# Two sequences through a hybrid encoder: in step, or one stage apart

### What does this kernel compute?

```python
def encoder_layer(x, ...):
    h = rms_norm(x, norm_mix_g)
    proj = h @ w_in
    ...
    attn = axial_gqa_attention(...)      # 8 heads, 2 key heads, softmax
    gla = gla_mixer(...)                 # 4 heads, decayed state, both directions
    mls = mlstm_mixer(...)               # 4 heads, both directions
    mixed = jnp.concatenate([attn, gla, mls], axis=-1)
    x = x + mixed @ w_out
    u = centred_dwconv(rms_norm(x, norm_ffn_g) @ w_up, conv_w, conv_b)
    gate, val = jnp.split(u, 2, axis=-1)
    return x + (jax.nn.silu(gate) * val) @ w_down

x = x_prompt, x_sample: for l in range(2): x = encoder_layer(x, ...)
```

### What does the change do?

The work is cut into four runs, one per layer and sequence: run n is sequence n modulo 2. While TensorE does the feed-forward matmuls of run n, the head groups of run n+1 are worked off in places between them: each engine's code is a generator, and after each piece of the feed-forward part every engine takes one step of the head groups. There are 172 places in a feed-forward part and 106 steps in one run's head groups. Only the head groups of run 0 stand alone, and the feed-forward part of run 3. Weights are loaded and split once per run (388 units of 512 KB, before 194), and GpSimd computes the low parts. The head groups work with four of the eight PSUM banks, the feed-forward part with the other four; score and exponential buffers go from three to two.

```diff
+def weight_units():
+    units = [(0, "in", u) for u in range(N_IN)]
+    for n in range(N_RUN):
+        late = [(n - 1, "d", FT - 2), (n - 1, "d", FT - 1)] if n else []
+        units += [(n, "out", 0), (n, "out", 1)] + late + [(n, "out", o) for o in range(2, KT)]
+        if n + 1 < N_RUN:
+            units += [(n + 1, "in", u) for u in range(N_IN)]
+        for j in range(0, FT, 2):
+            units += [(n, "g", j), (n, "v", j)]
+            if j:
+                units += [(n, "d", j - 2), (n, "d", j - 1)]
+            units += [(n, "g", j + 1), (n, "v", j + 1)]
+    return units + [(N_RUN - 1, "d", FT - 2), (N_RUN - 1, "d", FT - 1)]
...
-                def ffn_lo(kind, j):
-                    dve.wait_ge(f_hi[kind], j + 1)
-                    dve.tensor_tensor(wlo[:, kind, :, :], raw[:, kind, :].rearrange("p (k c) -> p k c", k=KT),
-                                      whi[:, kind, :, :].bitcast(F32), ALU.subtract).then_inc(f_lo[kind], 1)
...
+        @block.gpsimd
+        def _(pool):
+            for u in range(len(UNITS)):
+                pool.wait_ge(hi_ready, u + 1)
+                pool.tensor_tensor(wlo[:, u % SPLIT, :, :], raw[:, u % RAW, :].rearrange("p (k c) -> p k c", k=KT),
+                                   whi[:, u % SPLIT, :, :].bitcast(F32), ALU.subtract).then_inc(lo_ready, 1)
...
+            def up(n, kind, j):
+                s = n % NSEQ
+                u = PLACE[n, kind, j]
+                pe.wait_ge(lo_ready, u + 1)
+                if j >= 1:
+                    pe.wait_ge({"g": g_conv, "v": v_conv}[kind], n * FT + j)
+                k = 0
+                for cut in UP_CUTS:
+                    while k < cut:
+                        mm = passes3(ps[:, "gv".index(kind), :], weights(u % SPLIT, k),
+                                     (hh[s][:, k, :], hl[s][:, k, :]), k == 0, k == KT - 1)
+                        k += 1
+                    if k == KT:
+                        mm.then_inc(up_psum[kind], 1)
+                    yield
+            def down(n, pair):
+                slots = [PLACE[n, "d", 2 * pair + i] % SPLIT for i in range(2)]
+                pe.wait_ge(lo_ready, PLACE[n, "d", 2 * pair + 1] + 1)
+                pe.wait_ge(actl_ready, n * FT + 2 * pair + 2)
+                for o in range(KT):
+                    done = pair * KT + o
+                    if done >= 2:
+                        pe.wait_ge(d_added, n * NP * KT + done - 1)
+                    for i in range(2):
+                        mm = passes3(ps[:, 2 + o % 2, :], weights(slots[i], o), (acth[:, i, :], actl[:, i, :]),
+                                     i == 0, i == 1)
+                    mm.then_inc(d_psum, 1)
+                    if o % 2:
+                        yield
+            def feed_forward(n):
+                pe.wait_ge(h_ready, (norm_ffn(n) + 1) * KT)
+                if n + 1 < N_RUN:
+                    pe.wait_ge(act_evac, (n + 2) * E_ACT)
+                    pe.wait_ge(dve_evac, (n + 2) * E_DVE)
+                else:
+                    pe.wait_ge(o_added, (n + 1) * KT)
+                for pair in range(NP):
+                    yield from up(n, "g", 2 * pair)
+                    yield from up(n, "v", 2 * pair)
+                    if pair:
+                        yield from down(n, pair - 1)
+                    yield from up(n, "g", 2 * pair + 1)
+                    yield from up(n, "v", 2 * pair + 1)
...
+                for i in range(N_ATT + 3):
+                    if i < N_ATT:
+                        h, qt = divmod(i, SB)
+                        if i == 0:
+                            pe.wait_ge(qkT_act, 2 * (n + 1) * SB)
+                            pe.wait_ge(qkT_dve, (n + 1) * SB)
+                        if i >= 2:
+                            pe.wait_ge(prob_ready, b0 + i - 1)
+                        q = qs[:, h, qt * P:(qt + 1) * P]
+                        pe.matmul(ps[:, 4 + i % 2, :], q, ks[:, 1, h // 4, :], start=True, stop=False)
+                        pe.matmul(ps[:, 4 + i % 2, :], q, ks[:, 0, h // 4, :], start=False,
...
+                    yield
...
+            def head_groups(n):
+                yield from attention(n)
+                yield from linear_attention(n)
+                yield from mlstm(n)
+                yield from gather(n)
+            project_in(0, lambda e: None)
+            for _ in head_groups(0):
+                pass
+            for n in range(N_RUN):
+                for o in range(KT):
+                    project_out(n, o)
+                    if o == 1 and n:
+                        for _ in down(n - 1, NP - 1):
+                            pass
+                    if n + 1 < N_RUN:
+                        if o == 3:
+                            sum_squares(norm_in(n + 1))
+                        elif o == 4:
+                            spread(norm_in(n + 1))
+                if n + 1 < N_RUN:
+                    def norm_between(e):
+                        if e == 3:
+                            sum_squares(norm_ffn(n))
+                        elif e == 6:
+                            spread(norm_ffn(n))
+                    project_in(n + 1, norm_between)
+                    others = head_groups(n + 1)
+                    for _ in feed_forward(n):
+                        next(others, None)
+                    for _ in others:
+                        pass
+                else:
+                    sum_squares(norm_ffn(n))
+                    spread(norm_ffn(n))
+                    for _ in feed_forward(n):
+                        pass
+                    for _ in down(n, NP - 1):
+                        pass
...
+            def split_until(u):
+                while split[0] < min(u, len(UNITS)):
+                    n = split[0]
+                    act.wait_ge(raw_full[n % RAW], 16 * (n // RAW + 1))
+                    if n >= SPLIT:
+                        act.wait_ge(*unit_used(n - SPLIT))
+                    act.activation(whi[:, n % SPLIT, :, :], raw[:, n % RAW, :].rearrange("p (k c) -> p k c", k=KT),
+                                   ACT.Copy).then_inc(hi_ready, 1)
+                    split[0] += 1
+            def split_after(*unit):
+                split_until(PLACE[unit] + SPLIT + 1)
...
+                for pair in range(NP):
+                    j = 2 * pair
+                    if pair:
+                        conv_v(j - 1)
+                    yield
+                    if pair:
+                        product(j - 1)
+                    yield
+                    if pair:
+                        low_part(j - 1)
+                    yield
+                    conv_g(j)
+                    yield
+                    yield
+                    yield
+                    conv_v(j)
+                    if pair:
+                        add_down(n, pair - 1, 0)
+                        add_down(n, pair - 1, 1)
+                        yield
+                        product(j)
+                        add_down(n, pair - 1, 2)
+                        add_down(n, pair - 1, 3)
+                        yield
+                        add_down(n, pair - 1, 4)
+                        add_down(n, pair - 1, 5)
+                        yield
+                        add_down(n, pair - 1, 6)
+                        add_down(n, pair - 1, 7)
+                        yield
+                        low_part(j)
+                    else:
+                        product(j)
+                        low_part(j)
+                    yield
+                    yield
+                    yield
+                    conv_g(j + 1)
+                    yield
+                    yield
+                    yield
```

More of the change, by code:

```diff
@@ L47 @@
 FT = DFF // P
[L48 to L52, removed]
+NP = FT // 2
 CH = 32
@@ L83, with norm_in, norm_ffn @@
 NVEC = 24
+N_ATT = AH * SB
+GATE_STEPS = 8
+KV_HALF = NCH // 2
+ML_PERIOD = 6
+ML_STEPS = 9
+UP_CUTS = (3, 6, 8)
+def norm_in(n):
+    return 0 if n == 0 else 2 * n - 1
+def norm_ffn(n):
+    return 2 * n + 2 if n < N_RUN - 1 else 2 * n + 1
+def weight_units():
[11 more added lines that the diff above has]
+    return units + [(N_RUN - 1, "d", FT - 2), (N_RUN - 1, "d", FT - 1)]
+UNITS = weight_units()
+PLACE = {u: i for i, u in enumerate(UNITS)}
 def build(nc, x_in, w_units, w_ffn, vecs, w2p, qkg, convp, rope, gmask, chunkmask, lmask, sel,
@@ new lines, in _ @@
+            load_unit(2)
+            for dst, src in ((gam, gmask), (cmask, chunkmask), (mmask, lmask)):
+                sp.dma_start(dst[:], src).then_inc(consts_loaded, 16)
+            for l in range(DEPTH):
+                sp.dma_start(convs[:, l, :, :], convp[l]).then_inc(consts_loaded, 16)
+            sp.dma_start(x[1][:], x_in[:, :, SEQ:T]).then_inc(x1_loaded, 16)
+            for u in range(3, len(UNITS)):
+                load_unit(u)
+                n, kind, i = UNITS[u]
+                if kind == "out" and i == 3 and n >= 1:
+                    store_x(n - 1)
```

(318 more changed lines are left out.)

2034 lines of the change are left out of this document (902 added, 1132 removed).

### Where does the old version spend its time?

How to read it: one execution, slowest core, us unless ns; L and a number is a source line. 1 busy time by engine, 2 the same in 40 slices (tenths; PEclk the granted TensorE clock), 3 DMA queues, 4 the chain that set the end, 5 groups by cost and what they waited for, 6 DMA issues and landing times.

```text
span 3279.8 us, 41387 instructions
## 1 busy us (share of the span) xinstructions
PE 2919.6 (89%) x16292; PEld 2435.9 (74%) x16292; DVE 1914.4 (58%) x2737; ACT 939.7 (29%) x1457; POOL 0.2 (0%) x4
## 2 busy tenths in 40 slices
PE   6999878778799999999889988797697999999997
PEld 6987766567688787878679867665676878788785
DVE  5532775664466666576646236756635675666666
ACT  3112641343222222222221145414323222222222
POOL 0000000000000000000000000000000000000000
PEclk9999985579899999999989999755698999999998
DMA  4110000002011111111121100000020111111111
GB/s 170 50 48 17 1 1 1 7 1 104 13 58 38 57 39 41 55 38 58 58 76 39 53 9 1 1 1 7 1 104 33 39 39 57 38 58 38 54 42 58
DMA packets 35624, 131.55 MB, mean 40 GB/s; under 512 B 4196, under 2 KB 5732, under 8 KB 35244
## 3 DMA queue, kind: packets, MB, share of 16 engines
q1 hardware_dynamic: 35500, 129.82, 11.3%
HBM read 117.22 MB, written 12.58 MB: 40 GB/s over the span
## 4 chain that ended last, share of the span: by engine, by line
PE 82%; DVE 10%; issue 4%; ACT 3%; DMA 1%; SPq 0%; DVEq 0%; ACTq 0%; PEldq 0%
PE ps L433 22%; PE ps L435 22%; PE ps L434 21%; PE ps L695 3%; PE ps L551 3%; PE ps L614 2%; PE ps L620 1%; DVE x L1630 1%; PE ps L582 1%; PE ps L540 1%; DVE sqsum L1120 1%; PE ps L678 1%; PE ps L529 1%; PE ps L679 1%; PE ps L530 1%
## 5 line engine op out<-in xcount | busy, mean ns | idle before, releaser
L433 PE MATMUL ps<-hh,wlo 128*128 128x512 f32 x1952 | 769.5, 394 | 61.0 <-PE ps L435 38.3
L435 PE MATMUL ps<-hh,whi 128*128 128x512 f32 x1952 | 762.0, 390 | 0.0
L434 PE MATMUL ps<-hl,whi 128*128 128x512 f32 x1952 | 761.6, 390 | 0.0
L1630 DVE TENSOR_TENSOR x<-x,ps 128x512 f32<-128x512 f32 x704 | 482.4, 688 | 284.9 <-PE ps L435 284.7
L433 PEld LDWEIGHTS ps<-hh,wlo 128*128 128x128 f32 x1952 | 367.3, 188 | 170.5 <-issue 94.0
L435 PEld LDWEIGHTS ps<-hh,whi 128*128 128x128 f32 x1952 | 367.4, 188 | 77.8
L434 PEld LDWEIGHTS ps<-hl,whi 128*128 128x128 f32 x1952 | 367.7, 188 | 73.6
L433 PE MATMUL ps<-acth,wlo 128*128 128x512 f32 x704 | 280.7, 399 | 17.0 <-DVE actl L1648 14.3
L435 PE MATMUL ps<-acth,whi 128*128 128x512 f32 x704 | 278.2, 395 | 0.0
L433 PE MATMUL ps<-whi,hl 128*128 128x256 f32 x896 | 256.6, 286 | 24.0 <-DVE wlo L1149 20.3
L434 PE MATMUL ps<-actl,whi 128*128 128x512 f32 x704 | 276.0, 392 | 0.0
(11 more groups left out here) (212 smaller groups left out, 3645.5 us busy)
## 6 DMA issues: line engine op xcount, KB each, us to landing
raw<-d_w_ffn SPq DMA_DIRECT2D x132, 512.0 KB, 4.9
raw<-d_w_units SPq DMA_DIRECT2D x62, 512.0 KB, 3.9
d_x_out<-x SPq DMA_DIRECT2D x24, 512.0 KB, 2.6
x<-d_x_out SPq DMA_DIRECT2D x2, 4096.0 KB, 13.6
x<-d_x_in SPq DMA_DIRECT2D x8, 512.0 KB, 7.8
mR<-d_sel SPq DMA_DIRECT2D x2, 400.0 KB
w2s<-d_w2p SPq DMA_DIRECT2D x2, 256.0 KB, 2.6
cmask<-d_chunkmask SPq DMA_DIRECT2D x1, 256.0 KB, 3.0
```

Source lines behind the costliest of these rows:

```text
L433: pe.matmul(out, stat[1], mov[0], start=first, stop=False)
L434: pe.matmul(out, stat[0], mov[1], start=False, stop=False)
L435: return pe.matmul(out, stat[0], mov[0], start=False, stop=last)
L1630: dve.tensor_tensor(xs, xs, ps[:, 4 + o % 2 * 2 + s, :], ALU.add).then_inc(d_done, 1)
```

### What were the times without the change?

| | |
|---|---|
| time, median of three | 3288.72 us (3281.54 to 3290.49) |
| span of the profiled execution | 3279.8 us; no time is listed for it beside its span |
| TensorE busy | 2919.6 us (89%), 16292 matmuls |
| VectorE, ScalarE, GpSimd busy | 1914.4 us, 939.7 us, 0.2 us |
| granted TensorE clock, mean | 0.907 |
| moved by DMA | 131.55 MB |

### What happened to the run time?

The kernel now needs 6.0% less time.

The changed kernel takes 3089.05 us (3081.22 to 3099.72, four runs) where the kernel before takes 3288.86 us beside it: a ratio of 0.9396, 95% interval 0.9374 to 0.9418. The profiled execution is the one of 3081.22 us, with a span of 3079.4 us.

What follows compares the result with a forecast made beforehand. TensorE was taken to bound the kernel. Start (45 us), first projection (131), first head groups alone (260), three runs (658 each) and the last (437) gave 2847 us; 130 us of stalls led to 2980 us, range 2810 to 3180.

Steps and rivals of the forecast that it cites:

- Head groups in the places cost 115 us of TensorE's work and 42 us of stalls: Between feed-forward matmuls: about 115 us full-clock work per sequence, plus 0.4 us stall at each of 318 places, 130 us together.
- Head groups alone: 260 us: First head groups, with fewer buffers and nothing beside them: 260 us.
- The other terms: Rest of the sum: 45 us for the start, 131 first input projection, 658 each for three runs, 437 for the last.
- GpSimd keeps up, off the path: Weight splits: a unit is used for 5.6 us; GpSimd keeps up at under 4.5 times VectorE's 1217 ns.
- The rival, 1.6 us of stall at every place: Late head-group steps hold up feed-forward work in in-order queues: 318 places cost 509 us, total 3356 us; slower given 0.10.

Runs made afterwards that it cites:

- run 0: Not a follow-up: first of the changed kernel's four runs, each one layer of one sequence; its head groups stand alone and take 295 us.

### Why was the prediction right, and where its terms were off?

The forecast was 2980 us with a range of 2810 to 3180, and faster; the kernel takes 3089.05 us, 6.0% less than before. The direction and the reason hold.

**The main cause: interleaving.** Three of the four runs (one layer of one sequence each) have their head groups in places between the dense feed-forward matmuls of the run before, where a run's head groups cost 168 us in place of 304 us. With the head groups put back ahead of the feed-forward part, and all else as changed, the kernel took 3492.64 us: interleaving is worth 404 us. TensorE's clock in the head groups alone averaged 0.59 to 0.65, and 0.97 to 0.98 in the shared stretches. About half of the 136 us per run is this clock (TensorE's busy time for a run falls from 217 to 145 us), the other half is waiting (idle time falls from 87 to 23 us), as the next piece of the feed-forward part fills the gaps.

**Almost three quarters of it was paid in advance.** To be interleaved, the sequences had to be taken one at a time. Before, both sequences' head groups took 455.5 and 464.5 us, 230 us per run; one sequence alone takes 295 to 311 us. Four runs alone cost 1213 us in place of 920, 293 us more. About half of that is busy time of TensorE, at mean clocks of 0.59 to 0.64 where it had 0.73 and 0.71, the rest is idle time. That one sequence has fewer steps to fill its own waits is the likely reason; fewer buffers and PSUM banks came with the same edit, and the two were not run apart. With three of the four runs interleaved the sum is 295 + 504.5 = 799.5 us, 120.5 us less than before.

**The other 80 us of the gain are the dense part.** Start, output projections, feed-forward parts, norms and tail took 1820 us before and take 1726 us now, while the input projections went from 539.5 to 554 us. The norms, of which most of one sequence now run under matmuls of the other, do not explain it by the waits on record: TensorE waited 46.5 us for their results before and 45.9 us now. What is gone are waits for VectorE's low weight parts in the feed-forward loop (20.8 us) and for the low parts of the activations (14.3 us), and 41.4 us (8.6 of them in the input projections) that the profile puts down to TensorE's own last passes. Which edit took away which is not shown.

**"Head groups in the places cost 115 us of TensorE's work and 42 us of stalls": the sum was 157, measured 168, in another mix.** Beside a feed-forward part alone (354.5 us), a shared stretch has 145 us more of TensorE's busy time and 23 us more of its idle time, 0.21 us per step where 0.4 were set. So work was put too low and stalls too high, and the two errors partly cancel. The 115 us came from two windows of the kernel before and a length of 210 us per sequence. The whole stretch there gives 350.05 x 0.73 = 256 us for two sequences, 128 us each, over 230 us; run 0 alone gives 203.93 x 0.65 = 133 us.

**"Head groups alone: 260 us": measured 295.** The prediction gave no working for what it added to the 115 us of work. Of the 295 us, 133 are work at full clock, 71 are what the low clock adds to it (mean 0.65, down to 0.50), and 91 are idle. Half of the 35 us is thus the work that was put too low.

**The other terms.** The sum was 2977 us; the profiled execution spans 3079.4, 102 us more. The head groups alone are 35 us of that. The three runs with head groups in the places took 2163 us from output projection to the end of the feed-forward part, where 2104 were forecast with stalls: 59 us, half of it from the places and half from the rest of these runs. The last run took 458 us for 437, the first input projection 138 us for 131, and the start only 25 us for 45. That the total came within 4% owes something to terms that erred in opposite ways.

**"GpSimd keeps up, off the path": it keeps up, but not for nothing.** A low part takes it 2452 ns, far below the 5.6 us for which a unit is used by the prediction's estimate, and the profile puts 4.1 us of TensorE's waiting down to it. What was not priced is that VectorE is slowed beside it: a product of two 512-column tiles in SBUF takes 1381 ns on average in place of 686, and VectorE's busy time is 1703.8 us where it is 1493.0 us with seven eighths of GpSimd's work left out. In that run the kernel took 3036.42 us, 53 us less, half of the distance to the forecast; but it also has each low part ready earlier, so that all 53 us are VectorE's slowing is likely but not shown. With the low parts back on VectorE the kernel took 3105.32 us, so moving them still gained about 16 us.

**The rival, 1.6 us of stall at every place, did not come about.** The added idle time is 0.21 us per place. Each engine takes one step per place, and a result is asked for one or more places after its inputs; at 3.6 us per place (386 us for 106 steps) it is mostly there.

### What carries over to other kernels?

Where a stage waits on several engines and its TensorE clock is low, put independent dense matmuls between its steps: here a stage of 304 us cost 168 us. Price first what the independence costs; here it was a third more time for the same stage alone (304 to 230 us per run). By these numbers, and an estimate only, interleaving two of the four runs would have given back 272 of the 293 us paid, and not have gained on the head groups at all. When elementwise work moves to GpSimd, count what it does to VectorE operations that read SBUF alone.

### What did the runs show of the hardware?

VectorE's slowing beside GpSimd follows the operands. Subtracting two SBUF tiles of 1024 columns took 1212 ns where GpSimd was all but idle (the kernel with the head groups ahead of the feed-forward part: 5 of 311 us). In the changed kernel it took 2038 ns on average, 1214 in run 0, where GpSimd is all but idle too, and 2312 in the places of run 1. A product of two 512-column tiles took 686 ns with no work on GpSimd, 688 with seven eighths of that work left out, 1381 in the changed kernel and 1822 in the kernel with the head groups ahead. Additions with an input in PSUM stayed at 686 ns. Rows of the kernel with the head groups ahead of the feed-forward part:

```profile
L1332 DVE TENSOR_TENSOR accv<-accv,accg 128x512 f32<-128x512 f32 x88 | 160.3, 1822 | 5.0
...
L1336 DVE TENSOR_TENSOR actl<-accv,acth 128x512 fp32r<-128x512 f32 x88 | 60.9, 693 | 35.3 <-ACT acth L875 33.8
...
L1499 DVE TENSOR_TENSOR ktil<-G 128x1024 f32<-128x1024 f32 x8 | 9.7, 1212 | 0.1
...
L1444 DVE TENSOR_SCALAR G<-G 128x1024 f32<-128x1024 f32 x8 | 5.6, 694 | 0.3
```

There the product runs in stretches in which GpSimd works, and the subtraction of 1024 columns does not. The Trainium skill, SBUF — State Buffer, section "SBUF: two separate sides", says that GpSimd and VectorE share a port pair, which the one that starts first holds for its whole instruction, and that VectorE operations with two SBUF inputs are among those concerned; the rows agree. A product delayed by 1136 ns on average, less than the 2429 ns of a GpSimd instruction in that kernel, fits a wait for an instruction that is under way. So does the second row: it has two SBUF inputs too and stands in the same feed-forward loop, but took 693 ns, so not every such operation is hit. One input can be enough: clamping one SBUF tile of 1024 columns, the last row above, took 694 ns there and 1148 ns on average in the changed kernel (696 in run 0, 1297 in the places of run 1):

```profile
L1444 DVE TENSOR_SCALAR G<-G 128x1024 f32<-128x1024 f32 x8 | 9.2, 1148 | 0.3
```
